# Splitting the first layer's modulation load between the prologue and the delta heads

## The diff under test

Only the first 2048 columns of the first layer's map are loaded in the prologue, as 8 pieces of 128 rows by 2048 columns (1 MB each), accumulated over the 8 pieces in four PSUM banks, copied at once, and turned. The statistics of the first norm stand ahead of these matmuls. The other 4096 columns go through the heads: each head now takes ten tiles (4 of the first layer, 6 of the second) in groups of 2, 3 and 5 where it had 1, 2 and 3. VectorE takes in the modulation in three parts.

```diff
...
 M_UNIT = KT * 2 * P
-N_MOD = 24
+N_FIRST = KT
 N_SLOT = 6
-MOD_PER_HEAD = 6
-MOD_COL = 400
+EARLY_PER_HEAD = 4
+MOD_PER_HEAD = 10
+MOD_COL = 344
 
...
             sb("raw_kept", [P, 2 * UNIT], F32, turned)
-            mod_row = sb("mod_row", [P, 2 * N_MOD * P], F32, turned)
+            mod_row = sb("mod_row", [P, 2 * D], F32, turned)
         with ExitStack() as moe:
...
 
-            def mod_unit(i, s):
-                dst = m_slot[s][:, 0:KT * 256].rearrange("p (k m) -> p k m", k=KT)
-                src = mod_w[0].rearrange("(k p) m -> p k m", p=P)[:, :, bass.ds(i * (N_SLOT * 256) + s * 256, 256)]
-                sp.dma_start(dst, src).then_inc(sem(f"mod_in{s}"), 16)
-
-            for s in range(N_SLOT):
-                mod_unit(0, s)
-            with sp.Fori(1, N_MOD // N_SLOT) as i:
-                for s in range(N_SLOT):
-                    sp.wait_ge(sem("mod_used"), i * N_SLOT + (s + 1 - N_SLOT))
-                    mod_unit(i, s)
-            pairs(8, lambda i, s: square_unit(dn_w_in[0], i * 2 + s, s), "split", U_DN_IN, ("mod_used", N_MOD))
+            for k in range(KT):
+                if k >= N_SLOT:
+                    sp.wait_ge(sem("mod_used"), k - N_SLOT + 1)
+                sp.dma_start(m_slot[k % N_SLOT][:, 0:2 * D], mod_w[0, k * P:(k + 1) * P, 0:2 * D])\
+                    .then_inc(sem(f"mod_in{k % N_SLOT}"), 16)
+            pairs(8, lambda i, s: square_unit(dn_w_in[0], i * 2 + s, s), "split", U_DN_IN, ("mod_used", N_FIRST))
 
...
                 for i in range(MOD_PER_HEAD):
-                    sp.wait_ge(sem("mod_used"), h * MOD_PER_HEAD + (N_MOD + i - 1))
+                    sp.wait_ge(sem("mod_used"), h * MOD_PER_HEAD + (N_FIRST + i - 1))
+                    if i < EARLY_PER_HEAD:
+                        layer, col = 0, h * (EARLY_PER_HEAD * P) + (2 * D + i * P)
+                    else:
+                        layer, col = 1, h * ((MOD_PER_HEAD - EARLY_PER_HEAD) * P) + (i - EARLY_PER_HEAD) * P
                     sp.dma_start(raw[i % 2][:, 0:KT * P].rearrange("p (k m) -> p k m", k=KT),
-                                 mod_w[1].rearrange("(k p) m -> p k m", p=P)
-                                 [:, :, bass.ds(h * (MOD_PER_HEAD * P) + i * P, P)])\
+                                 mod_w[layer].rearrange("(k p) m -> p k m", p=P)[:, :, bass.ds(col, P)])\
                         .then_inc(sem(f"loaded{i % 2}"), 16)
             pairs(2, lambda i, s: square_unit(dn_w_out[0], i * 2 + s, s), "split", U_DN_OUT,
-                  ("mod_used", N_MOD + H * MOD_PER_HEAD))
+                  ("mod_used", N_FIRST + H * MOD_PER_HEAD))
             with sp.Fori(0, N_FFN) as e:
...
             head_products()
-            pairs(2, U_DN_OUT, N_MOD)
+            pairs(2, U_DN_OUT, H * MOD_PER_HEAD // 2)
             with pool.Fori(0, N_FFN) as e:
-                expert_units(e * PER_EXPERT + U_FFN, N_MOD)
-            pairs(8, U_SC_IN, N_MOD)
+                expert_units(e * PER_EXPERT + U_FFN, H * MOD_PER_HEAD // 2)
+            pairs(8, U_SC_IN, H * MOD_PER_HEAD // 2)
 
...
 
-            def mod_rows(i, s, first):
-
-                pe.wait_ge(sem(f"mod_in{s}"), i * 16 + 16)
-                if not first:
-                    pe.wait_ge(sem("mod_row"), i * N_SLOT + (s + 1 - N_SLOT))
-                w = m_slot[s][:, 0:KT * 256].rearrange("p (k m) -> p k m", k=KT)
+            def modulation():
+
+                pe.wait_ge(sem("cond"), 2)
+                pe.wait_ge(sem("rms"), 1)
                 for k in range(KT):
-                    mm = pe.matmul(psum[0:2, s, 0:256], cond[:, k, :], w[:, k, :], start=(k == 0), stop=(k == KT - 1))
-                mm.then_inc(sem("mod_used"), 1)
-
-            def modulation():
-
-                pe.wait_ge(sem("cond"), 2)
-                pe.wait_ge(sem("x_evac"), TT)
-                for s in range(N_SLOT):
-                    mod_rows(0, s, True)
-                with pe.Fori(1, N_MOD // N_SLOT) as i:
-                    for s in range(N_SLOT):
-                        mod_rows(i, s, False)
-                pe.wait_ge(sem("mod_row"), N_MOD)
-                for m in range(2 * N_MOD):
+                    pe.wait_ge(sem(f"mod_in{k % N_SLOT}"), 16 * (k // N_SLOT + 1))
+                    for b in range(4):
+                        mm = pe.matmul(psum[0:2, b, :], cond[:, k, :], m_slot[k % N_SLOT][:, 512 * b:512 * b + 512],
+                                       start=(k == 0), stop=(k == KT - 1))
+                    mm.then_inc(sem("mod_used"), 1)
+                pe.wait_ge(sem("mod_row"), 1)
+                for m in range(2 * KT):
                     mm = pe.transpose(psum[:, 6, 2 * m:2 * m + 2], mod_row[0:2, m * P:(m + 1) * P], same[0:2, 0, 0:2])
...
                     w = raw[i % 2][:, 0:KT * P].rearrange("p (k m) -> p k m", k=KT)
+                    if i < EARLY_PER_HEAD:
+                        col = h * (2 * EARLY_PER_HEAD) + (MOD_COL + 2 * i)
+                    else:
+                        col = h * (2 * (MOD_PER_HEAD - EARLY_PER_HEAD)) + (MOD_COL + 64 + 2 * (i - EARLY_PER_HEAD))
                     for k in range(KT):
-                        mm = pe.matmul(psum[:, 7, bass.ds(h * (2 * MOD_PER_HEAD) + (MOD_COL + 2 * i), 2)],
+                        mm = pe.matmul(psum[:, 7, bass.ds(col, 2)],
                                        w[:, k, :], cond[:, k, :], start=(k == 0), stop=(k == KT - 1))
...
                 pe.wait_ge(sem("head"), h + 1)
-                next_modulation(h, range(0, 1))
+                next_modulation(h, range(0, 2))
                 for n, i in enumerate((1, 0)):
...
                     output_sum(h - 1)
-                next_modulation(h, range(1, 3))
+                next_modulation(h, range(2, 5))
                 for d in (1, 0):
...
                 tile_mm(2, kk, kk, "gram")
-                next_modulation(h, range(3, MOD_PER_HEAD))
+                next_modulation(h, range(5, MOD_PER_HEAD))
                 W("silu", 3)
...
                 mm.then_inc(sem("x_t"), 1)
+            norm(0)
             modulation()
             pe.wait_ge(sem("mod_evac"), 1)
-            norm(0)
-            pe.wait_ge(sem("rms"), 1)
             square_units(8, U_DN_IN, a_hi, a_lo, after=0)
...
 
-            def mod_rows(i, s, first):
-                act.wait_ge(sem("mod_used"), i * N_SLOT + (s + 1))
-                dst = mod_row[0:2, 256 * s:256 * s + 256] if first else mod_row[0:2, bass.ds(i * (N_SLOT * 256) + 256 * s, 256)]
-                act.activation(dst, psum[0:2, s, 0:256], ACT.Copy).then_inc(sem("mod_row"), 1)
-
-            for s in range(N_SLOT):
-                mod_rows(0, s, True)
-            with act.Fori(1, N_MOD // N_SLOT) as i:
-                for s in range(N_SLOT):
-                    mod_rows(i, s, False)
             norm(0, "x_evac", TT)
-            act.wait_ge(sem("alpha"), 2)
+            act.wait_ge(sem("mod_used"), N_FIRST)
+            act.activation(mod_row[0:2, 0:2 * D].rearrange("q (b c) -> q b c", b=4), psum[0:2, 0:4, :], ACT.Copy)\
+                .then_inc(sem("mod_row"), 1)
+            act.wait_ge(sem("alpha"), 1)
             norm_hi(0, 0)
...
         def _(dve):
-            def norm(q, w_of, out=None):
+            def norm(q, w_of, out=None, between=None):
                 for k in range(1, KT):
...
                 dve.wait_ge(sem("rstd"), q + 1)
+                if between is not None:
+                    between()
                 n = q % 2
...
 
-            def modulation(layer):
-
-                bank, c0 = (6, 0) if layer == 0 else (7, MOD_COL)
-                if layer == 0:
+            def modulation(part):
+
+                layer, m0, m1, bank, c0 = ((0, 0, 16, 6, 0), (0, 16, 48, 7, MOD_COL), (1, 0, 48, 7, MOD_COL + 64))[part]
+                if part == 0:
                     dve.wait_ge(sem("mod_turned"), 1)
                 else:
-                    dve.wait_ge(sem("mod_used"), N_MOD + H * MOD_PER_HEAD)
+                    dve.wait_ge(sem("mod_used"), N_FIRST + H * MOD_PER_HEAD)
+                if part == 2:
                     dve.wait_ge(sem("evacuated"), U_SC_IN)
-                b = col2[:, C_MODB + 48 * layer:C_MODB + 48 * layer + 48].unsqueeze(2).broadcast_to([P, 48, 2])
-                dve.tensor_tensor(mod[:, :, :], psum[:, bank, c0:c0 + 96].rearrange("p (m w) -> p m w", w=2), b, ALU.add)\
-                    .then_inc(sem("mod_evac"), 1)
-                dve.wait_ge(sem("mod_evac"), layer + 1)
-                for n in range(2):
+                b = col2[:, C_MODB + 48 * layer + m0:C_MODB + 48 * layer + m1].unsqueeze(2).broadcast_to([P, m1 - m0, 2])
+                dve.tensor_tensor(mod[:, m0:m1, :], psum[:, bank, c0:c0 + 2 * (m1 - m0)]
+                                  .rearrange("p (m w) -> p m w", w=2), b, ALU.add).then_inc(sem("mod_evac"), 1)
+                dve.wait_ge(sem("mod_evac"), part + 1)
+                for n in ((0,), (1,), (0, 1))[part]:
```

(28 more changed lines are left out.)

## What the kernel has to compute

```python
for i in range(DEPTH):                     # DEPTH = 2
    mod = silu(cond) @ mod_w[i] + mod_b[i] # mod_w[i] is 1024 x 6144
    sh1, sc1, g1, sh2, sc2, g2 = split(mod, 6)
    h = rmsnorm(x, norm_w[i, 0]) * (1 + sc1) + sh1
    y = deltanet(h) if i == 0 else shortconv(h)   # deltanet: 8 heads
    x = x + g1 * y
    h = rmsnorm(x, norm_w[i, 1]) * (1 + sc2) + sh2
    y = swiglu(h) if i == 0 else top2_of_8_experts(h)
    x = x + g2 * y
y = rmsnorm(x, final_norm)
```

## The kernel as it stood

| what | value |
|---|---|
| median time | 3578.36 us |
| the profiled execution: its own time is the span of its trace | 3566.9 us, 11.5 us below the median |
| busy share of the span: TensorE matmul, weight load, VectorE, ScalarE, GpSimd | 87%, 78%, 39%, 24%, 31% |
| chain that ended last, largest parts: TensorE, issue, GpSimd | 36%, 32%, 12% |
| 0 to 50 us: DMA share, moved | 0.89, 284 GB/s |
| 50 to 100 us: TensorE busy, DMA share, moved | 50.00 us, 0.86, 279 GB/s |
| 500 to 700 us (delta heads): TensorE busy, granted clock, DMA share | 173.90 us, 0.74, 0.14 |
| norm before the projection: one square on ScalarE, reciprocal on VectorE | 0.74 us, 4.15 us |
| 512 KB load into `raw` from the modulation map, issue to landing (median) | 3.9 us |

### Profiler output for the unedited kernel

One profiled execution on the slowest core, in us unless ns is written; L12 is line 12 of the kernel. 1 busy time (PEld: TensorE's weight loads), 2 busy tenths in 40 slices (PEclk: granted clock), 3 DMA queues, 4 the chain that ended last, 5 costly groups with the idle time before them and its releaser, 6 DMA issues.

```text
span 3566.9 us, 51011 instructions
## 1 busy us (share of the span) xinstructions
PE 3105.9 (87%) x20306; PEld 2798.3 (78%) x20306; DVE 1386.0 (39%) x1990; ACT 871.5 (24%) x1266; POOL 1120.6 (31%) x365
## 2 busy tenths in 40 slices
PE   7699888888888887799998797678999999999995
PEld 3499777777777776699998787667878888888784
DVE  0400346654665462411111342453443443443344
ACT  0200223222223221210110200223333333433431
POOL 1256022202220241365665363023232332323320
PEclk9799678767876777899999898689999999999996
DMA  9233201110111020122222121034444444544541
GB/s 296 75 126 110 72 25 51 39 53 18 50 38 53 18 70 16 46 85 61 71 81 66 47 71 36 0 95 149 137 129 136 149 124 130 162 123 135 155 136 53
DMA packets 428010, 311.10 MB, mean 87 GB/s; under 512 B 12146, under 2 KB 393067, under 8 KB 427883
## 3 DMA queue, kind: packets, MB, share of 16 engines
q1 hardware_dynamic: 414698, 286.08, 27.0%
q10 hardware_dynamic: 13184, 23.07, 1.9%
HBM read 294.96 MB, written 14.16 MB: 87 GB/s over the span
## 4 chain that ended last, share of the span: by engine, by line
PE 36%; issue 32%; POOL 12%; DVE 4%; ACT 2%; DMA 1%; DVEq 0%; POOLq 0%; SPq 0%; ACTq 0%
PE psum L529 14%; POOL m_lo L380 9%; PE psum L513 7%; PE psum L666 2%; PE psum L683 2%; PE psum L658 2%; POOL w_hi L421 2%; PE psum L577 2%; PE psum L673 2%; PE psum L508 1%; PE psum L689 1%; POOL w_lo L424 1%; DVE xt L1357 1%; PE psum L776 1%; ACT vn L976 1%
## 5 line engine op out<-in xcount | busy, mean ns | idle before, releaser
L380 POOL TENSOR_TENSOR m_lo<-m_raw,m_hi 128x2048 fp32r<-128x2048 f32 (+1 forms) x81 | 356.5, 4401 | 787.0 <-ACT m_hi L1097 787.0
L760 PE MATMUL psum<-he_hi,m_hi 128*128 128x192 f32 x1584 | 452.7, 286 | 35.0 <-POOL m_lo L380 34.8
L760 PE MATMUL psum<-he_lo,m_hi 128*128 128x192 f32 x1584 | 449.5, 284 | 33.7 <-issue 33.7
L421 POOL TENSOR_TENSOR w_hi<-raw,zero 128x2048 fp32r<-128x2048 f32 (+2 forms) x68 | 249.2, 3665 | 681.5 <-PE psum L529 582.1
L529 PE MATMUL psum<-a_hi,w_hi 128*128 128x320 f32 x1728 | 400.6, 313 | 63.9 <-DVE a_lo L1161 32.8
L760 PE MATMUL psum<-he_hi,m_lo 128*128 128x192 f32 x1584 | 450.0, 284 | 0.0
L529 PE MATMUL psum<-a_lo,w_hi 128*128 128x320 f32 x1728 | 396.9, 311 | 0.0
L529 PE MATMUL psum<-a_hi,w_lo 128*128 128x320 f32 x1728 | 396.5, 311 | 0.0
L1097 ACT ACTIVATE m_hi<-m_raw 128x2048 fp32r<-128x2048 f32 (+1 forms) x164 | 290.4, 1771 | 351.0 <-DMA m_raw<-in_moe_w_dram 278.5
L457 POOL TENSOR_TENSOR ml<-lt,level 128x640 f32<-128x640 f32 x80 | 124.8, 1567 | 782.3 <-PE psum L513 782.1
L760 PEld LDWEIGHTS psum<-he_hi,m_hi 128*128 128x128 f32 x1584 | 320.0, 202 | 41.6 <-issue 41.0
(11 more groups left out here) (289 smaller groups left out, 5240.2 us busy)
## 6 DMA issues: line engine op xcount, KB each, us to landing
m_raw<-in_moe_w_dram SPq DMA_DIRECT2D x274, 512.0 KB, 4.6
raw<-in_mod_w_dram SPq DMA_DIRECT2D x48, 512.0 KB, 3.9
raw<-in_ffn_w_dram SPq DMA_DIRECT2D x44, 512.0 KB, 4.9
mod_raw<-in_mod_w_dram SPq DMA_DIRECT2D x16, 1024.0 KB, 7.2
raw<-in_dn_w_in_dram SPq DMA_DIRECT2D x32, 512.0 KB, 4.4
m_raw<-in_moe_w_dram SPq DMA_DIRECT2D x54, 256.0 KB, 2.7
raw<-in_sc_w_in_dram SPq DMA_DIRECT2D x24, 512.0 KB, 4.4
projected<-stage ACTq DMA_DIRECT2D x16, 640.0 KB, 3.1
```

The lines of the kernel that those rows point to most:

```text
L380: eng.tensor_tensor(m_lo[q][:, 0:n], m_raw[j % 2][:, 0:n], m_hi[q][:, 0:n].bitcast(F32), ALU.subtract)\
L421: pool.tensor_tensor(w_hi[s][:, 0:cols], raw[s][:, 0:cols], zero[:, :].broadcast_to([P, cols]), ALU.add)\
L760: mm = pe.matmul(psum[:, q, g * CAP:(g + 1) * CAP], w[:, c:c + P], v[:, k, :], start=(k == 0 and n == 0), stop=(k == KT - 1 and n == 2))
```

## A guess before measuring

TensorE was taken to bound the kernel before the projection and, through its in-order queue, in the heads. 120 us added less 67 us removed made it 53 us slower: 3630 us predicted, range 3588 to 3664.

## Measured

Slower: a run takes 1.7% more time than it did.

The changed kernel takes 3631.1 us (median of 4 runs, 3623.6 to 3645.0) against 3573.7 us before (4 runs). The ratio is 1.0173, with a 95% interval from 1.0139 to 1.0206: the kernel became slower by about 57 us. The profiled execution is 54.9 us longer than that of before.

What follows compares the result with a forecast made beforehand.

Steps and rivals of the forecast that it cites:

- The heads: Eight heads: four more tiles each cost 13 to 17 us a head, some 120 us, nearly all on the path.
- What a tile costs: Tiles in the heads: 1.8 us with weights ready, 3.57 us after idle time; a load takes 3.9 us with two buffers.
- The prologue: Before the projection: 192 products become 32 of 512 columns; the projection starts about 80 us into the span, 67 us earlier.
- Everything behind the heads: After the heads: small extra VectorE steps worth a microsecond or two; no other change was forecast.
- The sum: Whole kernel: 120 us added in the heads, 67 us removed in the prologue, 53 us slower.
- The strongest way to the other side: Loads in time, clock high, first group in VectorE's gap: heads pay about 50 us, prologue returns 70, kernel takes 3558 us.

## Review

### Why the prediction came out right, and where a term did not

The main cause of the slowdown is the four extra tiles in each head. With the heads changed alone, and the prologue left as it was, the kernel took 3694.4 us against 3571.0 us, 123 us more; in the traces the cheaper prologue gives 54 us of that back. Another 15 us were gained in stages that the change does not touch.

1. *The heads: forecast about 120 us.* Measured 124 us in the traces, from the first tile to the norm after the heads (1047.8 us before, 1171.8 us after), and 123 us when this part alone was changed. The forecast had TensorE's queue as the chain in the heads, so that nearly all of a tile's cost is paid. That held: in this stage TensorE is busy for 116.3 us more and idle for 7.7 us more.

2. *What a tile costs: forecast as loads that land too late, and half speed after each wait.* Half right. The waits for loads did grow, from 15.7 to 36.4 us, but the larger part is the tiles' own length: 115.4 us for 32 more tiles, 3.6 us each, because 51 of 80 took over 3 us. With five buffers for the loads in place of two, no tile waited for a load any more, and the heads' stage fell by 44 us (1171.8 to 1127.4 us; the kernel from 3631.1 to 3590.3 us). But 46 of 80 tiles still took over 3 us, and the stage stayed 80 us above the one before. The half clock doesn't need the wait: in one group of five tiles, 14.5 us with TensorE never idle, the first took 1.84 us and the last three 3.55 us each, at a granted clock of 0.59 in the mean. What lowers it during such tiles was not tried; that a matmul of only 2 moving columns does is a guess.

3. *The prologue: forecast 67 us earlier.* Measured 56.6 us at the start of the projection (147.01 to 90.45 us) and 54 us at the first tile of the heads. The forecast was 80 us: the norm's sum, 32 products, copying and turning, and the split of one unit. Each came out within 2 us, and the split ended at 80.06 us. The step that failed is an overlap: VectorE's scaling of the norm was given no time, as if it ran free beside that split. Before, GpSimd split two units while the norm still made its sum, and VectorE's first four scalings then took 1.94 us. Now the sum is made earlier, the split falls on the scalings, and they take 13.82 us. Holding GpSimd back until the norm was done made them 1.94 us again, and moved the first tile of the heads by 0.4 us only (one run): in either order the time up to the heads was the same. GpSimd's own operations kept their length (3.60 and 4.49 us), so VectorE is the one that waits. The Trainium skill has a rule for this in "SBUF — State Buffer", section "SBUF: two separate sides": a VectorE operation with two SBUF inputs and a GpSimd operation that reads SBUF share a pair of ports under an exclusive lock. These scalings read two SBUF tensors; the trace agrees with 13.82 us against 1.94 us.

4. *Everything behind the heads: forecast as a microsecond or two for VectorE's extra steps, and nothing for the stages that stay the same.* This was the missed term. The stages behind the heads took 15 us less in the traced runs, 20.7 us of it in the routed experts, against 5.7 us more in the two stages before them. That the place of TensorE's code can move them by such amounts is shown. Repeating 16 small transposes in the old kernel, which moves the later code by 32 instructions, made it 56 us faster (3514.9 us), and its packets of code (the loads of program text in the profile) fell from 110 to 38. In the old and the changed kernel the loop over routed experts is loaded anew in every turn, with nine packets of 16,384 bytes; in the moved one it isn't. Moving the changed kernel's code by 128 instructions took 37.6 us from it (3631.1 to 3593.5 us) though the added transposes cost 7.5 us. How the 20.7 us between two kernels that both reload come about is open: the old one's eight stalls, 33.7 us, are gone in the changed one, but there TensorE is busy for 23 us more in this stage, at a granted clock of 0.91 instead of 0.93.

5. *The sum.* 124 - 54 = 70 us; 15 us less behind the heads leave 55 us, against the forecast of 53 us. The total is so close by luck: 13 us too much hoped for from the prologue and 15 us less behind the heads, neither of which was foreseen, cancel. With the loops of both kernels kept from being loaded again, the changed kernel is behind by 78.6 us (3593.5 - 3514.9), of which 7.5 us less 1 us are the added transposes; that leaves about 72 us. It is near 124 - 54, but not proof of it: in the traces of these two kernels the heads and the prologue make about 66 us, and 10 us more lie in the routed experts (1232.0 against 1221.6 us) for a reason that is not known.

6. *The strongest way to the other side* needed loads in time, a high clock, and a first group hidden in VectorE's gap. The first was brought about with five buffers, and the clock didn't come with it. Of the gap, 1.46 us before the matmul behind the first group in the head shown, the second tile used all, but it cost 3.4 us. The kernel with five buffers was still 0.3% slower than before.

### What to carry to other kernels

Work moved into a gap is free only if the engine has a gap there in its own queue: look at the in-order queue of the engine that ends the chain, price one unit of the work at the clock and the waits of that place, and multiply. When an engine's work is moved earlier, see what it ran beside before and what it runs beside after. And when a stage that the change doesn't touch moves by tens of microseconds, compare the packets that load code before looking for a cause in the data: a loop near the size of the engine's buffer can be loaded in every turn or never, by a shift of a few instructions, and two versions should be compared with that held equal.

### What the runs showed of the hardware

- Code comes in packets of 16,384 bytes. Counted from the programs at 256 instructions a packet, the loop over routed experts has about 1706 TensorE instructions, that over dense experts about 1657. One offset of the code, fitted to these kernels and not read, puts every one of these loops that was reloaded over eight pieces and every one that wasn't over seven. For the changed kernel moved by 128 instructions (not reloaded, 38 packets) and by 32 (reloaded, 119 packets) this was forecast. Why a loop over eight pieces takes nine packets a turn is open.
- The stall sits at the edge of a piece: with 262 instructions more ahead of the loop, a whole piece of 256 and 6, it came three matmuls earlier in it (each is a weight load and a matmul), after four in place of seven. The stalls are 33.7 us of the 51 us by which the routed experts became shorter when the old kernel's loop was no longer reloaded. In the changed kernel a reloaded loop without any such stall of over 1 us was still 20 us slower than the one that fits.
- The Trainium skill, "Advanced Engine Details and Errata", section "ISA Cache", gives 128 KB for TensorE and 16 KB or 256 instructions for a line. The packets agree with the line. By the size alone eight pieces would stay (an estimate, 128 KB by 16 KB), and here a loop over eight was reloaded nine packets a turn. The same section says "Only 2 cache lines!"; the loop over seven pieces, with no packet of code from 2500 to 3400 us, does not agree.
- TensorE ran 14.5 us without a gap at a granted clock of 0.59 while it did matmuls of 2 moving columns: the first tile took 1.84 us, the last three 3.55 us each.
- Beside GpSimd's split, VectorE's four scalings took 13.82 us in place of 1.94 us, while the split's operations kept their 3.60 and 4.49 us.
